# A second span's experts, computed densely from streamed tables instead of from fetched rows (RWKV-7 / short-conv / PEER block, one core)

**Profiler page.** One profiled execution on the slowest core, in us unless ns is written; L12 is line 12 of the kernel. 1 busy time (PEld: TensorE's weight loads), 2 busy tenths in 40 slices (PEclk: granted clock), 3 DMA queues, 4 the chain that ended last, 5 costly groups with the idle time before them and its releaser, 6 DMA issues.

```text
span 4107.6 us, 37101 instructions
## 1 busy us (share of the span) xinstructions
PE 1834.9 (45%) x15152; PEld 1546.9 (38%) x15152; DVE 3273.6 (80%) x3421; ACT 397.3 (10%) x559; POOL 2019.9 (49%) x1028
## 2 busy tenths in 40 slices
PE   8999998964999755557183443000000000000000
PEld 6899977853788654423172332000000000000000
DVE  4875554999996699975878888988888878888877
ACT  2642232010230000100000000000000000000000
POOL 0000000226322345553635655667877778878766
PEclk9999999987999866678596776555555555555555
DMA  3432244988999898989898898889999999999998
GB/s 128 154 117 92 84 174 189 344 340 338 354 356 360 334 351 304 347 347 411 325 409 340 352 363 328 319 328 377 394 385 366 376 346 384 390 367 401 375 349 324
DMA packets 178874, 1306.59 MB, mean 318 GB/s; under 512 B 19856, under 2 KB 19984, under 8 KB 20240
## 3 DMA queue, kind: packets, MB, share of 16 engines
q0 software_dynamic: 147456, 1073.81, 67.8%
q1 hardware_dynamic: 31248, 230.40, 14.7%
HBM read 1299.94 MB, written 4.19 MB: 317 GB/s over the span
## 4 chain that ended last, share of the span: by engine, by line
DVE 27%; POOL 24%; DMA 21%; PE 19%; issue 8%; ACT 1%; DVEq 0%; SPq 0%; POOLq 0%; ACTq 0%
POOL gath L1428 24%; DMA gath<-in_peer_v,pick_i 14%; DVE gath L1009 8%; DMA gath<-in_peer_u,pick_i 7%; PE bank L534 6%; DVE acc L1015 5%; PE bank L556 3%; PE bank L530 2%; PE bank L531 2%; PE bank L532 2%; PE bank L592 1%; PE bank L593 1%; PE bank L730 1%; PE bank L732 1%; PE bank L731 1%
## 5 line engine op out<-in xcount | busy, mean ns | idle before, releaser
L1428 POOL DMA_INDIRECT gath<-in_peer_u,pick_i x512 | 961.2, 1877 | 1497.8 <-DVE pick_i L1393 702.5
L1015 DVE SCALAR_TENSOR_TENSOR acc<-gath,gates,acc 128x2048 f32<-128x2048 f32 x512 | 1204.0, 2352 | 260.3 <-DMA gath<-in_peer_v,pick_i 235.5
L1428 POOL DMA_INDIRECT gath<-in_peer_v,pick_i x512 | 1058.6, 2068 | 570.7 <-DVE acc L1015 431.3
L1009 DVE CUSTOM_DVE_ANT_0 gath<-gath,h 128x2048 f32<-128x2048 f32 x512 | 1169.0, 2292 | 148.5 <-DMA gath<-in_peer_u,pick_i 138.1
L534 PE MATMUL bank<-hT,ring 128*128 128x256 f32 (+1 forms) x3680 | 819.4, 383 | 31.7 <-DVE hT L1104 30.4
L534 PEld LDWEIGHTS bank<-hT,ring 128*128 128x128 f32 x3680 | 701.6, 192 | 139.1 <-DVE hT L1104 31.0
L556 PE MATMUL bank<-S 64*64 64x64 f32 x3712 | 179.6, 251 | 60.8 <-DVE hT L1279 21.8
L556 PEld LDWEIGHTS bank<-S 64*64 64x64 f32 x3712 | 165.9, 164 | 73.6 <-DVE hT L1279 22.4
L532 PE MATMUL bank<-acc_r,ring_r 128*128 128x258 f32 x675 | 192.0, 284 | 0.0
L754 PE MATMUL bank<-S 128*128 128x128 f32 x256 | 40.1, 307 | 304.3 <-issue 304.3
L754 PEld LDWEIGHTS bank<-S 128*128 128x128 f32 x256 | 37.4, 217 | 309.8 <-issue 308.8
(11 more groups left out here) (237 smaller groups left out, 2459.6 us busy)
## 6 DMA issues: line engine op xcount, KB each, us to landing
ring<-in_w_in SPq DMA_DIRECT2D x96, 1024.0 KB, 5.9
ring<-in_wq SPq DMA_DIRECT2D x64, 1024.0 KB, 8.9
ring<-in_w_out SPq DMA_DIRECT2D x32, 1024.0 KB, 6.2
S<-in_x SPq DMA_DIRECT2D x8, 1024.0 KB, 9.7
gath<-in_peer_u,pick_i POOLq DMA_INDIRECT x512, 7.7
gath<-in_peer_v,pick_i POOLq DMA_INDIRECT x512, 7.6
S<-in_lora_in SPq DMA_DIRECT2D x2, 2304.0 KB, 11.6
S<-in_keys SPq DMA_DIRECT2D x2, 2048.0 KB, 12.4
```

The source lines that it names most:

```text
L1009: ins = dve.tensor_tensor_reduce(gath[:, slot, :], gath[:, slot, :], h2[:, b, :], 1.0, 0.0, ALU.mult, ALU.add, dots[:, b, k:k + 1])
L1015: ins = dve.scalar_tensor_tensor(out=acc[:, b, :], in0=gath[:, slot, :], scalar=gates[:, b, k:k + 1], in1=acc[:, b, :], op0=ALU.mult, op1= ...
L1428: pool.indirect_dma_start(gath[:, slot, :], None, A[("peer_u", "peer_v")[table]], bass.IndirectOffsetOnAxis(ap=pick_i[:, span % 2, b, k:k ...
```

**Timings so far.**

- median of 3 runs: 4028.77 us (4025.18 to 4049.0)
- span of the profiled execution: 4107.6 us
- PE busy: 1834.9 us (45%)
- DVE busy: 3273.6 us (80%)
- POOL busy: 2019.9 us (49%)
- ACT busy: 397.3 us (10%)
- DMA moved: 1306.59 MB, mean 318 GB/s; of it 1073.81 MB by the indirect fetches
- chain that ended last: DVE 27%, POOL 24%, DMA 21%, PE 19%, issue 8%

**Task.**

```python
def peer_ffn(h, wq, keys, u_tab, v_tab):
    q = (h @ wq).reshape(B, S, PEER_HEADS, 2, PEER_HALF)
    s = jnp.einsum('bshcd,hcnd->bshcn', q, keys)
    top_s, top_i = lax.top_k(s, PEER_TOPK)
    cand = top_s[..., 0, :, None] + top_s[..., 1, None, :]
    cand_s, cand_i = lax.top_k(cand.reshape(B, S, 8, 256), PEER_TOPK)
    e1 = take_along_axis(top_i[..., 0, :], cand_i // 16)
    e2 = take_along_axis(top_i[..., 1, :], cand_i % 16)
    expert = e1 * 128 + e2
    gates = jax.nn.softmax(cand_s, axis=-1)
    ...
    u = jnp.take(u_tab, it, axis=0)            # it: 128 experts of each token
    act = jax.nn.gelu(jnp.einsum('pd,pkd->pk', xt, u)) * gt
    vv = jnp.take(v_tab, it, axis=0)
    return jnp.einsum('pk,pkd->pd', act, vv)
```

**Patch.** The first span's experts are fetched as before. The second span's are computed densely: all 16384 experts against all 256 tokens, with a gate of zero for those that a token did not pick.

Both tables go through the same ring of three slots as the weights. The U table is laid out anew on the host as `peer_uT`, 128 contiguous tiles of 1 MiB, each the transposed rows of 128 experts with the same e2. The V table stays as it is; tile e2 takes the rows e1*128+e2 for e1 of 0 to 127, so its 128 rows of 8 KiB lie 1 MiB apart. Eight tiles make a segment, and the segments run U0, U1, U2, V0, U3, V1 and so on to U15, V13, V14, V15.

- `u_tile`: 16 products of 128 by 256 into half a PSUM bank; ScalarE copies each pair of tiles out and squares it (`d_copies`), VectorE and ScalarE take turns for the gelu (`inner_of`, `d_tanh`, `gelu_of`).
- `v_tile`: 8 products of 128 by 512, with the gated activations as the stationary operand and the tile as the moving one, added up over the eight tiles of a segment in all eight banks; `sum_up` adds the banks to `x_mid`.
- The gates: after the picks, e1, e2 and the halved softmax are transposed (`turned3`). For each token `hots` makes two one-hot matrices on VectorE, TensorE multiplies them to the token's 128 by 128 table of gates (`gate_batch`), ScalarE copies it to a stage buffer and writes it to DRAM (`gate_scr`, 16 MiB). `load_G` reads back 1 MiB for each group of eight tiles, in runs of 512 bytes, and `by_gates` multiplies.
- The rows: only 512 are left. `OWN` is unchanged (42); `ROWS` deals 204 into the second span's stages instead of 508; the other 266 go into the dense segments by `rows_in_segment`, 10 U rows into U0 and 256 V rows over U1 to V13.
- h2 of the second span goes to S, where the keys were, so SP issues the keys after that span's transposes, behind the third query tile. `pick_i` has no second buffer. `final(0)` moves behind V14.

```diff
-ROWS = {"norm": 10, "lora": 8, "turn": 8, "low": 14, "head": 40, "conv": 30, "scan": 104,
-        "scan_v": 14, "gate": 14, "w_out": 46, "norm2": 24, "side": 196}
+ROWS = {"norm": 6, "lora": 4, "turn": 4, "low": 8, "head": 28, "conv": 20, "scan": 68,
+        "gate": 4, "w_out": 14, "norm2": 8, "side": 40}
...
+GROUP = 8
+GROUPS = NKEYS // GROUP
+AHEAD = 2
+STAGE = 16
+BATCH = 8
+SEGMENTS = [("U", g) for g in range(AHEAD)]
+for _g in range(GROUPS):
+    if _g + AHEAD < GROUPS:
+        SEGMENTS.append(("U", _g + AHEAD))
+    SEGMENTS.append(("V", _g))
+TILES = [(kind, g, j) for kind, g in SEGMENTS for j in range(GROUP)]
+U_ROWS_END, ROWS_END = 0, SEGMENTS.index(("V", GROUPS - 3))
...
+            v_rows = A["peer_v"].rearrange("(e1 e2) d -> e2 e1 d", e2=NKEYS)
+            for i, (kind, g, j) in enumerate(TILES):
+                m, slot, _ = ring_item(1, RING_PER_SPAN + i)
+                sp.wait_ge(ring_used, m - RING + 1)
+                src = A["peer_uT"][g * GROUP + j] if kind == "U" else v_rows[g * GROUP + j]
+                sp.dma_start(ring[:, slot, :], src).then_inc(ring_ready[slot], 16)
+                if (kind, g, j) == ("U", AHEAD, 2):
+                    load_G(0)
+                    load_G(1)
+                if (kind, j) == ("V", 2) and g + 2 < GROUPS:
+                    load_G(g + 2)
...
+            def v_tile(g, j):
+                for b in (0, 1) if j == GROUP - 1 else (1, 0):
+                    if j == 0:
+                        if b:
+                            pe.wait_ge(act_made, g + 1)
+                            if g:
+                                pe.wait_ge(summed, 8 * g)
+                        else:
+                            pe.wait_ge(d_out, 2 * PAIRS_G * min(g + AHEAD + 1, GROUPS))
+                    for n in range(4):
+                        mm = pe.matmul(banks[4 * b + n][:, :], act_g[g % (AHEAD + 1)][:, j * SPAN + b * P:j * SPAN + (b + 1) * P],
+                                       ring[:, slot, n * 512:(n + 1) * 512], start=(j == 0), stop=(j == GROUP - 1))
...
+            def gate_batch(n):
+                pe.wait_ge(hots_made, n + 1)
+                for half in range(2):
+                    for t in range(4):
+                        mm = pe.matmul(bank[:, t * NKEYS:(t + 1) * NKEYS], hot1[n % 2][:, 4 * half + t, :],
+                                       hot2[n % 2][:, 4 * half + t, :], start=True, stop=True)
+                    mm.then_inc(gate_tile, 1)
...
+            def hots(n):
+                dve.wait_ge(turned3_out, 3)
+                if n >= 2:
+                    dve.wait_ge(gate_tile, 2 * (n - 1))
+                dve.tensor_tensor(hot2[n % 2], by_pick_T[:, 1, ts].unsqueeze(2).to_broadcast([P, BATCH, NKEYS]),
+                                  c_("iota").unsqueeze(1).to_broadcast([P, BATCH, NKEYS]), ALU.is_equal)
+                for t in range(BATCH):
+                    u = n * BATCH + t
+                    ins = dve.tensor_scalar(hot1[n % 2][:, t, :], c_("iota"), by_pick_T[:, 0, u:u + 1],
+                                            by_pick_T[:, 2, u:u + 1], ALU.is_equal, ALU.mult)
+                ins.then_inc(hots_made, 1)
...
-            rows((SPANS - 1) * ROWS_SPAN + U - next_row)
-            gelus(SPANS - 1)
-            rows(BLOCKS * PICKS)
-            final(SPANS - 1)
+            for i, (kind, g) in enumerate(SEGMENTS):
+                if i < AHEAD:
+                    continue
+                if kind == "U" and g > AHEAD:
+                    by_gates(g - AHEAD)
+                for j in range(PAIRS_G):
+                    if kind == "U":
+                        inner_of(g * PAIRS_G + j)
+                        gelu_of(g * PAIRS_G + j)
+                    rows(rows_in_segment(i, j, PAIRS_G))
+                if kind == "V":
+                    sum_up(g)
+                if i == ROWS_END + 1:
+                    final(0)
+            final(1)
```

More of the change, by code:

```diff
@@ L86, with rows_in_segment @@
 GATHERS = 4
[L87 to L93 removed]
+N_ROWS = BLOCKS * 2 * PICKS
+U = N_ROWS // 2
+ROWS = {"norm": 6, "lora": 4, "turn": 4, "low": 8, "head": 28, "conv": 20, "scan": 68,
+        "gate": 4, "w_out": 14, "norm2": 8, "side": 40}
 POINTS = 4
 OWN = [max(0, 3 * (i - POINTS) // 2 + 2) for i in range(HEADS * POINTS)]
[L96 to L97 removed]
+assert OWN[-1] + sum(ROWS.values()) <= U
+GROUP = 8
+GROUPS = NKEYS // GROUP
+PAIRS_G = GROUP // 2
+AHEAD = 2
+STAGE = 16
+STAGES = SPAN // STAGE
+BATCH = 8
+BATCHES = SPAN // BATCH
+SEGMENTS = [("U", g) for g in range(AHEAD)]
[5 more added lines that the diff above has]
+U_ROWS_END, ROWS_END = 0, SEGMENTS.index(("V", GROUPS - 3))
+def rows_in_segment(i, part, parts):
+    first, last, total = (0, U_ROWS_END, U - OWN[-1] - sum(ROWS.values())) if i <= U_ROWS_END else (
+        U_ROWS_END + 1, ROWS_END, N_ROWS - U)
+    if i > ROWS_END:
+        return 0
+    n, k = (last - first + 1) * parts, (i - first) * parts + part
+    return (k + 1) * total // n - k * total // n
 def row_of(r):
@@ new lines, in sum_up @@
+            def sum_up(g):
+                for i in range(8):
+                    b, n = divmod(i, 4)
+                    if i < 7:
+                        dve.wait_ge(v_mm, 7 * g + i + 1)
+                    else:
+                        dve.wait_ge(ring_used, tiles_used("V", g, GROUP - 1))
+                    cs = slice(n * 512, (n + 1) * 512)
+                    dve.tensor_tensor(x_mid[:, b, cs], banks[i][:, :], x_mid[:, b, cs], ALU.add).then_inc(summed, 1)
+            for j in range(PAIRS_G):
+                rows(rows_in_segment(0, j, PAIRS_G))
+                inner_of(j)
+                gelu_of(j)
```

314 lines of the change are left out of this document (235 added, 79 removed).

**Forecast.** It took the kernel as bound by 1024 fetched rows, each 1 MiB of DMA and 2.3 us of VectorE. Terms carried along one TensorE clock summed to 3963 us against 4107.6 profiled; the median forecast was 3900, range 3810 to 4060.

**After the run.** New time over old: 0.9693, so faster.

The changed kernel takes 3915.93 us (median of 4 runs, 3906.45 to 3917.84) against 4033.31 us for the kernel before (4 runs, 4025.18 to 4049.0). The ratio is 0.9693, 95% interval 0.9653 to 0.9733. Its profiled execution has a span of 3916.0 us.

A forecast was written before the change was run, and what follows sets the result against it.

The forecast's parts named there:

- First norm, projection tiles: Second span's front: 8 rows fewer, first tile about 966 instead of 985; tiles stay 410 us, ending at 1376.
- Scan and gates, 296 us: Stretch before the output projection: 59 fewer rows save 135 us, leaving 281, plus 15 for latencies; projection starts at 1672.
- Output projection, 112 us, and second norm, 22 us: Projection as before, its 14 rows covered, ending at 1784; after the norm query tiles start at 1806.
- Query tiles to the first one-hot, 312 us: Query part, picks and their turning: from 1806 to the first one-hot at 2118, within 2112 to 2134.
- Gate building, 138 us: 32 batches of one-hots in eight rounds of about 17.3 us; U2 starts at 2256, between 2230 and 2310.
- Dense part, 1694 us: Thirty segments of 55.2 us, 1656 us, plus 2 us for each of 14 V segments and 10 for joins; end 3950.
- End, 13 us: Last sums, square, norm and a store behind TensorE's end at 3950; the whole sum is 3963 us.
- Profile to median: Step from the 3963 us span to the median: 3887 if shrinking in proportion, nearer 3940 if overhead sits in fetches; 3900 said.
- the V segments bound by transfers: Dense part: strided tiles or eleven rows lower the rate; at 330 GB/s a V segment takes 63.5 us, 4015; chance 0.15.
- the second rival: Scan held by TensorE's and ScalarE's turns: only half of the 135 us come back, costing 65 us, 3965; chance 0.10.
- gate building: As a rival: slower scalar operations, VectorE and TensorE taking turns without overlap, 270 us instead of 138, 4030; chance 0.07.
- The better case, 3820 us: No spill in V segments, picks and one-hots at the early ends, shared overhead: 3820 us; chance 0.10.

The follow-up runs named there:

- experiment 4: The changed kernel with 32 of the 68 rows of the scan stage dealt to the dense segments instead: 3880.9 us.
- the repetition: The changed kernel run again without any difference, on the chip of the run with 32 scan rows moved: 3899.03 us.
- experiment 5: Experiment 4's kernel with 32 scan rows moved, also no rows in U0 and U1, and `by_gates(0)` ahead of the last rows of U2: 3951.52 us.
- experiment 3: The changed kernel with the dense part's 256 V rows dealt to V segments alone, V table strided and contiguous: 4109.66 and 4108.9 us.
- experiment 2: The changed kernel without the first span's 256 V rows, so that span's expert output is missing: 3895.87 us.

**Why the prediction held, point by point.**

The prediction was 3900 us in 3810 to 4060, faster by over 1%; the time is 3915.9. Its sum for the profiled span was 3963 and that span is 3916.0. So two parts of it missed, 47 us in the sum and 63 us in the step from profile to median, in opposite directions. That they nearly cancel is luck; the range was wide enough for either alone.

- **First norm, projection tiles**: forecast for the scan's start 1376. The first tile starts at 964.2 (forecast 966) and TensorE's last projection tile ends at 1368, 8 us early. So the stretch takes 404 us instead of 410: the rows taken out of it were counted as nothing, and 6 us went with them.
- **Scan and gates, 296 us**: 1369 to 1638.5 is 270 us. This term was mis-sized. I took 281 from 59 rows and added 15 us for latencies that rows no longer cover. There are none: VectorE is busy 252.97 of 264 us, and experiment 4 takes 70 us more off for 32 rows. Each row gave back 2.5 us there and 2.2 us here, and no other engine took over. The granted clock, 0.66 before, rose to 0.81 and 0.92 as the waits went.
- **Output projection, 112 us, and second norm, 22 us**: the projection ends at 1745.5 after 107 us, in part because TensorE waited 1.7 us for its tiles instead of 3.9, and the query tiles start at 1764.73, 19 us later (forecast 1806). The first block's sums and norm are done at 1743.4, before the last product, so of the 9 us of the four rows between the blocks 7 lie behind it.
- **Query tiles to the first one-hot, 312 us**: 1764.7 to 2079.8, 315 us. The picks ended at 2036.7, 272 us after the first query tile.
- **Gate building, 138 us**: 2079.8 to 2217.1, 137 us, with rounds of 17.4 us as worked out.
- **Dense part, 1694 us**: 1688. The 55.2 us segments are right. The rate of 412 GB/s in a V segment is right, and so is the margin: 51 us needed of 55.2 by the forecast, 6.6 us left by the trace. The 28 us for spills of V segments were 15.3 us in the profiled run and 0.2 in the repetition, and from the gate load, not from rows ahead of the sums. The gate load was named there, with a bound of 11 us in 16 places, and taken as covered. It nearly is in the changed kernel, and it is what experiments 4 and 5 ran into. The 10 us for the last joins were 1.8. V0's 10.3 us were not in the sum: two rows stand ahead of `by_gates(0)`, and with these behind it (experiment 5) 5.5 us are left. Slower products behind the waits make up the rest.
- **End, 13 us**: 11 us.
- **Profile to median**: this step failed. It took 63 us off the sum for an overhead of the profiler, and there is none to take off. In every later run the profiled execution is one of the timed ones, and its span is about 2 us below its own time (3916.0 and 3917.84, 3899.5 and 3901.31, 2682.2 and 2684.11). So the 79 us of the kernel before, told ahead of the prediction as profiler on against profiler off, are the difference between one long execution of that kernel and its median. It varies: 4019 to 4102 us over all runs, 4060 and more on one of the chips. The changed kernel stayed within 3896 to 3918 on those it ran on. A kernel that waits for fetches plausibly moves with the chip's transfers more than one that is set by TensorE, but no run shows which stage of it grows, and why that one execution was longer than all of these stays open.

Some of the recorded numbers are off without bearing on the forecast. By 3900 us the gain over 4028.77 is gone at 9.2 us a V segment, not 10.4, which is reckoned from the two spans; 72.3 us a segment make 4139, not 4135. Half of the scan's 135 us are 68, of which 15 were in the sum already, so that rival stands at 3952 and not 3965. And the eleven rows in front of the sums of a V segment are nine of its own and two of the U segment ahead.

The rivals: the V segments bound by transfers do exist, at 17 or 18 rows and at the price worked out in experiment 3, but not at eleven. The Trainium skill's row on HBM row pitch at large powers of two (DMA: Bandwidth & Descriptors) has copies at 164 GB/s for a pitch of 2 MiB where a padded pitch gave 214, so an estimate from it is up to a quarter less rate near a pitch of 1 MiB. The V tiles here show none: 407 to 412 GB/s with strided tiles and rows together, and 4109.66 against 4108.9 us for the strided and the contiguous table with the DMA engines full; the measurement decides. The scan followed its rows, against the second rival, and gate building was as slow as forecast and no slower. The better case, 3820 us, did not come: its spills stayed small, but the picks ended within their forecast and not early, the one-hots were no faster than the sum had them, and there was no overhead to share. What came out better than the sum, the scan above all, it did not name.

**What to carry to other kernels.**

When an engine stands idle for a third of the time and another is bound by fetches, computing all 16384 experts densely can beat fetching 128 for each token, because what counts is bytes and the idle engine: 256 MiB in order and 1777 us of TensorE against 512 MiB of fetches and 1351 us in which TensorE had next to nothing to do. It wins by little, 3%, and with the first span's rows running beside it for next to nothing (experiment 2). After such a change ask again which stage holds whose work: here rows moved out of the VectorE-bound scan into the TensorE-bound part were worth 2.2 us each at the front, and could be kept once one thing was put right. That thing is the general one: a load in short runs ahead of tiles in the same queue, beside fetches in long ones, should be laid out in long runs even if the store pays for it (its median landing is 5.1 us instead of 3.9 here), and it should be looked at by its longest landing time, not its median.

**What the runs showed of the hardware that was not expected.**

- One 1 MiB load in runs of 512 bytes took up to 45.9 us to land beside indirect fetches, where the same bytes in runs of 8 KiB took at most 15.1 us. The DMA engines were at a share of 1.02 and 412 GB/s in the 28 us in which TensorE waited for the tile behind it.
- With no fetch beside it the short-run load needs 4.0 to 4.5 us for its 2048 packets; with 1609 packets of 8 KiB from the fetches' queue among them it needed 37.3 us. Packets of 512 bytes took 27 ns, packets of 8 KiB about 310 ns.
- A pitch of 1 MiB between the 128 rows of a tile cost nothing measurable in time: 4109.7 us against 4108.9 contiguous on one chip, with 392 GB/s in a V segment, and 407 to 412 GB/s in those of the changed kernel. The median landing was 6.0 us against 5.3 in that pair.
- TensorE ran float32 products for 1688 us at a granted clock of 0.99, in segments of one kind that mostly agree within 0.1 us. After a wait of 7.58 us the granted clock was 0.50 for 4 us.
- Eight independent scalar operations of 128 by 128 on VectorE, 0.35 us each by their rows, take 2.14 us together, one every 0.27 us.
